# Stores of a two-pass hybrid layer issued one by one inside the step instead of together at its head

### What is the reference?

```python
def hybrid_layer(x, ...):                       # x (4, 8192, 1024) f32
    h = rms_norm(x, norm_in_g)
    proj = jnp.einsum('bsd,de->bse', h, w_in)   # w_in (1024, 5152)
    z, xbc, dt_raw, q, k, v, ga = jnp.split(proj, PROJ_SPLITS, axis=-1)
    xbc = silu(depthwise_conv5(xbc) + conv_b)   # 1536 channels
    xs, Bm, Cm = jnp.split(xbc, ...)            # x, B and C of the state space part
    y = ssd_forward(xs, dt, A_f, Bm, Cm) + ssd_backward(...) + d_skip * xs
    y_ssd = rms_norm(y * silu(z), ssd_norm_g)   # chunks of 128 positions, 16 heads of 64
    o = windowed_gqa(q, k, v, rel_bias, sink)   # 16 heads of 64, 4 KV heads, |i-j| <= 128
    y_attn = rms_norm(o * silu(ga), attn_norm_g)
    return x + jnp.concatenate([y_ssd, y_attn], -1) @ w_out   # w_out (2048, 1024)
# reference: rms_norm(hybrid_layer(x, ...), final_norm_g)
```

### What does the change do?

The stores of `hT` leave the head of the near step: tile 0 goes in slot 5 and tile 1 in slot 8. The stores of `xbcT` (of the step two back) go in slots 9 and 11. Within a slot they stand ahead of everything else that SyncE issues there. In the last step (`t == NS`) the stores of `xbcT` stay at the head. The bytes, the destinations and the semaphores are the same.

```diff
-    def sp_xst(c):
+    def sp_xst(c, us=(0, 1)):
         for n in lastc(c):
             sp.wait_ge(*freed(c, n))
-        sp.wait_ge(s_xst, 32 * (c - NF))
-        for u in range(2):
+        if us[0] == 0:
+            sp.wait_ge(s_xst, 32 * (c - NF))
+        for u in us:
             sp.dma_start(out=xbc_d[tile_of(c, u)], in_=flat(xbcT[c % 2][:, u])).then_inc(s_xst, 16)
...
         for t in range(NS + 1):
             c = t - 2
-            if c >= 0 and own(c):
+            if t == NS:
                 sp_xst(c)
-            if t < NS and own(t):
-                sp.wait_ge(s_hst, 32 * (t - NF))
-                for u in range(2):
-                    sp.wait_ge(s_hT[u], 16 * (t + 1))
-                    sp.dma_start(out=hT_d[tile_of(t, u)], in_=flat(hT[t % 3][:, u])).then_inc(s_hst, 16)
             for k in list(wrange(t))[:6]:
                 sp_weight(k)
             for s in range(nslots(t) + 1):
+                if t < NS and own(t) and s in (5, 8):
+                    u = 0 if s == 5 else 1
+                    if u == 0:
+                        sp.wait_ge(s_hst, 32 * (t - NF))
+                    sp.wait_ge(s_hT[u], 16 * (t + 1))
+                    sp.dma_start(out=hT_d[tile_of(t, u)], in_=flat(hT[t % 3][:, u])).then_inc(s_hst, 16)
+                if t < NS and c >= 0 and own(c) and s in (9, 11):
+                    sp_xst(c, (0,) if s == 9 else (1,))
```

### Where does the old version spend its time?

One profiled execution on the slowest core, in us unless ns is written; L12 is line 12 of the kernel. 1 busy time (PEld: TensorE's weight loads), 2 busy tenths in 40 slices (PEclk: granted clock), 3 DMA queues, 4 the chain that ended last, 5 costly groups with the idle time before them and its releaser, 6 DMA issues.

```text
span 1680.8 us, 53275 instructions; the slowest of 8 cores (1670.4 to 1680.8 us)
## 1 busy us (share of the span) xinstructions
PE 1473.3 (88%) x15728; PEld 1001.0 (60%) x15728; DVE 1222.7 (73%) x2961; ACT 1165.9 (69%) x2633; POOL 660.5 (39%) x838
## 2 busy tenths in 40 slices
PE   0688888889998999998889966899999999999996
PEld 0477777777777777777777743444444444444443
DVE  2467665448887888887778764787888887888884
ACT  4566666548888888888887763566666666666764
POOL 2001110001222222222222222577777777777775
PEclk9799999999999999999999987999999999999997
DMA  8799997248999899999999799766766776777763
GB/s 235 203 204 265 280 278 182 61 95 164 200 202 193 196 206 208 196 197 198 195 193 175 156 231 216 220 167 163 183 179 181 182 173 164 183 180 189 178 163 100
DMA packets 489060, 316.62 MB, mean 188 GB/s; under 512 B 417712, under 2 KB 424208, under 8 KB 488080
## 3 DMA queue, kind: packets, MB, share of 16 engines
q1 hardware_dynamic: 488784, 313.22, 80.1%
HBM read 139.60 MB, written 72.88 MB: 126 GB/s over the span
## 4 chain that ended last, share of the span: by engine, by line
PE 50%; issue 12%; DVE 10%; DMA 9%; ACT 9%; SPq 7%; POOL 1%; DVEq 1%; ACTq 0%; POOLq 0%
PE PJ L590 18%; PE PJ L1599 9%; PE PJ L1617 5%; PE QP L752 4%; DMA pT<-P 4%; SPq L472 3%; PE QP L1658 3%; DMA xf<-x 3%; DVE Lt L1812 3%; PE PX L658 2%; PE PX L774 2%; PE QP L658 2%; PE QP L1645 2%; DVE y L1850 2%; DMA stg<-w_in 1%
## 5 line engine op out<-in xcount | busy, mean ns | idle before, releaser
L590 PE MATMUL PJ<-hT,w_sb 128*128 128x256 bf16 x4128 | 498.6, 276 | 22.5 <-ACT xpad L902 8.2
L590 PEld LDWEIGHTS PJ<-hT,w_sb 128*128 128x128 bf16 x4128 | 400.0, 99 | 88.4 <-issue 30.9
L935 ACT ACTIVATE P<-LG,nm 128x384 bf16<-128x384 f32 (+1 forms) x512 | 306.3, 600 | 81.0 <-DMA pT<-P 50.9
L1185 DVE CUSTOM_DVE_ANT_0 LG<-QP,biasQ_sb,nsk 128x384 f32<-128x384 f32 (+1 forms) x512 | 287.8, 607 | 71.9 <-PE QP L752 61.1
L1599 PE MATMUL PJ<-wzg,hTc 128*128 128x512 bf16 x1024 | 246.8, 384 | 0.0
L1617 PE MATMUL PJ<-wo,catT 128*128 128x512 bf16 x1024 | 243.2, 382 | 0.4 <-DMA catT<-catbf 0.4
L1812 DVE SCALAR_TENSOR_TENSOR Lt<-QP,CBm 128x512 bf16<-128x512 f32 x256 | 175.5, 686 | 59.8 <-ACT QP L1721 52.1
L1599 PEld LDWEIGHTS PJ<-wzg,hTc 128*128 128x128 bf16 x1024 | 98.4, 98 | 115.6 <-issue 10.9
L1617 PEld LDWEIGHTS PJ<-wo,catT 128*128 128x128 bf16 x1024 | 99.0, 98 | 113.3 <-issue 4.0
L1721 ACT ACTIVATE QP<-QP 128x512 f32<-128x512 f32 x256 | 149.3, 584 | 16.9 <-PE QP L1658 16.8
L752 PE MATMUL QP<-KTz,QT 128*128 128x384 bf16 (+2 forms) x672 | 129.6, 292 | 19.3 <-DVE nm L1185 11.2
(11 more groups left out here) (165 smaller groups left out, 2940.2 us busy)
## 6 DMA issues: line engine op xcount, KB each, us to landing
xf<-x SPq DMA_DIRECT2D x64, 512.0 KB, 5.7
xr<-x SPq DMA_DIRECT2D x32, 512.0 KB, 4.6
os<-ob SPq DMA_DIRECT2D x31, 512.0 KB, 3.8
oc<-os SPq DMA_DIRECT2D x31, 512.0 KB, 5.4
out<-fin SPq DMA_DIRECT2D x31, 512.0 KB, 3.5
stg<-w_in SPq DMA_DIRECT2D x24, 512.0 KB, 6.5
xbcs<-xbcT SPq DMA_DIRECT2D x32, 384.0 KB, 5.2
xbc<-xbcs SPq DMA_DIRECT2D x32, 384.0 KB, 4.0
```

What stands on the lines that cost most here:

```text
L590: m = pe.matmul(out[:, c * 256:(c + 1) * 256].rearrange("p (a b) -> p a b", a=2), w_sb[:, kc, col + c * 128:col + (c + 1) * 128], hT[t % 3 ...
L935: ac.activation(P4[g % 3][:, (q % 2) * 2 + par, c0:384], LG[q % 4][:, par, c0:384], AF.Exp, scale=-1.0, bias=nm[m % 2][:, h:h + 1], accum_ ...
L1185: dv.tensor_tensor_reduce(out=LG[q % 4][:, par, c0:384], in0=QK[2 * (q % 2) + par][:, c0:384], in1=biasQ[:, h, c0:384], scale=-1.0, scalar ...
```

### How fast was the old version?

| | before |
|---|---|
| time, median of 3 runs (lowest to highest) | 1687.63 us (1684.38 to 1688.38) |
| span of the profiled execution, slowest core | 1680.8 us (cores from 1670.4) |
| TensorE matmul busy | 1473.3 us, 88% |
| VectorE busy | 1222.7 us, 73% |
| ScalarE busy | 1165.9 us, 69% |
| GpSimd busy | 660.5 us, 39% |
| share of the 16 DMA engines, main queue | 80.1% |
| chain that ended last: TensorE / DMA / sequencer of SyncE | 50% / 9% / 7% |
| of it the DMA pT<-P | 4% |

### What did the forecast say?

In the near steps TensorE was taken as busiest, with stores touching only the chain from exponentials over pT to the PV matmuls. 1687.6 - 10 given back + 4 taken = 1682 us, between 1674 and 1690.

### Faster or slower?

The kernel needs nearly the same time, 0.46% less.

| | before | after |
|---|---|---|
| time, median of all runs | 1688.01 us | 1679.11 us |
| ratio, with 95% interval | | 0.9954 (0.9937 to 0.9972) |
| profiled execution: slowest core | 1680.8 us | 1674.5 us |
| profiled execution: mean of the 8 cores | 1675.6 us | 1669.6 us |
| TensorE's waits for pT before the last step, mean of the 8 cores | 5.3 us | 1.0 us |

The kernel is faster by 0.46%. The ratio is that of executions in which neither die ran at a lowered clock; the others are left out of it.

A forecast was written before the change was run, and what follows sets the result against it.

The forecast's parts named there:

- What the change gives back: TensorE's waits for pT in the 15 near steps with attention: 0.65 us a step, about 10 us in all.
- What the change takes: Slot 10's transpose, behind a 384 KB xbc store: 1.2 us added, slack now and then overrun, 4 us in all.
- The slack of 1.2 us: Slot 10's transpose before the change: landed at 802.0 by the median, used at 803.24 without a wait.
- The net: Whole kernel: 1687.6 - 10 + 4 = 1682 us, rounded.
- the transposes of slots 6 and 8: Near steps: with 256 KB ahead and about 2 us of slack by estimate, they should hold.
- The way to the slower side: Slots 6, 8, 10 overrun: 1.3 us a step, 20 lost against 10 gained, 1698 us; slower by over 0.3%: 0.14.

### Why was the prediction right, and which of its terms were off?

The cause that was named, stores that make the transposes behind them land late, is the cause that was measured. Before, four stores of 1.28 MB together were issued at the head of each near step, right ahead of the DMA transposes of the exponentials (P to pT) that the PV matmuls need. The first transpose then landed after 6.8 us on the mean, at times 8.9 us; with the stores gone from the head it lands after 3.9 us. TensorE's waits for pT before the last step went from 5.3 to 1.0 us a core, and the stretch from the first P transpose to the last from 650.6 to 645.1 us; that is the larger part of the gain of 0.46%, some 7.8 us. With four 4 KB stores put at the head in their stead the stretch stayed at 644.7 us, so it was not the number of issues, while 512 or 768 KB left at the head still delayed the landing, to 5.5 and 5.7 us. With all four stores moved together behind the urgent transposes the stretch took 645.9 us.

The landing and the time do not go in step, because there is slack between them: with the stores gone the first PV matmuls start 3.3 us after the landing on the mean, with 512 or 768 KB left at the head 1.7 or 1.6 us, and with all of the stores there 0.6 us. So either half of the stores alone cost TensorE at most 0.8 us a core in waits for the transposes behind the head, and both together 5.0 us; with the xbc stores left there the time was 0.9948 of before, with the hT stores 0.9972.

The Trainium skill says in "DMA: Bandwidth & Descriptors", section "Queues, rings and completion order", that a copy is split over up to 16 rings and that each DMA engine consumes the descriptors of a ring in order. By that, a transpose's descriptors stand behind those of the stores issued ahead of it on the same queue, on each engine that both use; the traces agree as far as the landing goes, which grew from 3.9 to 5.5, 5.7 and 6.8 us with 0, 512, 768 and 1280 KB ahead.

Point by point:

- What the change gives back, forecast as 10 us: this term was mis-sized. It scaled the 5.6 us that the profiled core had waited between 640 and 1000 us to all 15 steps. But the waits are uneven: on that core they fell in six steps between 400 and 970 us, 1.3 us each on the mean, four of them inside the window. And it was the core with the most, 7.8 us before the last step, where the eight had 5.3 us on the mean. Of these, 5.0 us were waits for the first two transposes behind the head, and the change took away all of them; the waits in the last step, where the change leaves the xbc stores at the head, stayed (9.3 us a core before, 8.7 us after). With the 0.8 us of the next point, TensorE waits 4.3 us less for pT. All its idle time before the last step fell by 4.5 us (50.2 to 45.7 us a core), so about 1 us of the 5.5 us in the stretch is in no wait.
- What the change takes, forecast as 0.3 us a step, 4 us in all, from the xbc store ahead of the transpose of slot 10: this term was mis-sized too. That transpose lands 0.4 us later (4.4 to 4.8 us on the mean), not 1.2 us. The 1.2 us was a share, by bytes, of 3.9 us, and that was read off one late step (783.22 less 774.74, which is 8.5 us and not the 8.4 us stated, less the median); on the mean all the stores together added 2.95 us, of which 384 KB would be 0.9 us. The slack of 1.2 us was read rightly (1.2 us on the mean before, 0.6 us after), and it takes the delay in nearly all steps. The overrun exists: every wait for pT that is left before the last step stands at the PV matmuls of slot 11, 1.0 us a core where it was 0.2 us before, so the price is 0.8 us. It falls almost wholly in two steps. One is shown in TensorE's timeline of core 1 of after, the PV of slot 10, the QK matmuls, a projection and the PV of slot 11:

```profile
549.85 0.51 PE L778 MATMUL PX<-Vr,pT 128*128 128x64 bf16 x12
550.20 0.49 PE L756 MATMUL QP<-KTz,QT 128*128 128x384 bf16 x2
550.52 1.91 PE L594 MATMUL PJ<-hT,w_sb 128*128 128x256 bf16 x16
553.44 0.51 PE L778 MATMUL PX<-Vr,pT 128*128 128x64 bf16 x12 [1.01 <-DMA pT<-P]
```

  Cores 4 and 7 wait 1.46 and 1.52 us at the same place in the same step, the other five not at all: 0.5 us a core. Eight steps later six of the cores wait 0.28 to 0.56 us, 0.3 us a core, here core 5:

```profile
870.66 0.51 PE L778 MATMUL PX<-Vr,pT 128*128 128x64 bf16 x12 [0.56 <-DMA pT<-P]
```

  That the xbc store ahead is the cause fits the other kernels: with it in slot 9 (also with the small stores, and with the xbc stores alone moved) the waits there are 1.0 to 1.3 us a core, without it 0.2 to 0.4 us.
- The net, forecast as -6 us: the two errors have opposite signs and largely cancel (5.0 us in place of 10 given back, 0.8 us in place of 4 taken), so that the net came near the measured one is luck and not a sign that the terms were right. The mean of the cores in the profiled executions moved by 6.0 us, the timed runs by 0.46% or 7.8 us. The 2 us between them no trace assigns, nor the 1.7 us between the waits for pT and the mean of the cores; one profiled execution stands for each kernel.
- That the transposes of slots 6 and 8, each with a store of 256 KB ahead, would keep within their slack, put at about 2 us: so it was, no PV matmul waited for them. The transpose of slot 6 lands after 4.3 us (3.9 us before) and had 1.5 us of slack, that of slot 8 after 4.2 us (4.3 us before) with 2.1 us. All four stores together ahead of the transposes of slots 4 and 6 cost TensorE 0.6 us a core.
- The way to the slower side, overruns behind the transposes of slots 6, 8 and 10 in every step and 1698 us: it did not come. A store ahead added 0.4 us to the landing in slots 6 and 10 and nothing in slot 8.

The prediction spoke only of TensorE's wait. ScalarE had waited longer, 30.9 us a core, since the exponentials of a new tile need the buffer that the late transpose reads. One of these waits, in ScalarE's timeline of core 5 before:

```profile
783.22 0.62 ACT L935 ACTIVATE P<-LG,nm 128x384 bf16<-128x384 f32 x1 [4.25 <-DMA pT<-P]
```

But for 0.3 us on one core all of it is gone before the last step. It was worth little by itself: with the xbc stores left at the head ScalarE still waited 12.7 us and the kernel was as fast as with the whole change (0.9948 and 0.9954 of before).

### What carries over to other kernels?

A store that nobody waits for can still have a price if it is issued just ahead of a transfer that somebody does wait for, on the same queue. Look at the landing of that one transfer, not at the median of its kind: here the median was 4.5 us and the one that mattered took 6.8 us. Moving the burst behind the urgent transfers got most of the gain. And what a wait is worth is summed over all its occurrences on all cores, not scaled up from a window of the slowest one.

### What did the runs show of the hardware?

The issue time on the DMA queue is no fixed cost: the same two 256 KB stores took 1.8 us to issue behind two of 384 KB and 0.9 us without them (means of the 112 heads), and the first transpose took 3.0 us to issue on the mean before and 1.6 us after. In these runs a long issue on the queue thus went with bytes issued just ahead. And the landing did not grow evenly with the bytes ahead: 512 KB issued last added 1.6 us, 768 KB issued a little earlier 1.8 us, and both together 3.0 us.
